# Expert turns of two 64-token tiles become turns of three 32-token tiles, the third from a fifth weight buffer

**Trace summary.** How to read it: one execution, slowest core, us unless ns; L and a number is a source line. 1 busy time by engine, 2 the same in 40 slices (tenths; PEclk the granted TensorE clock), 3 DMA queues, 4 the chain that set the end, 5 groups by cost and what they waited for, 6 DMA issues and landing times.

```text
span 1605.4 us, 22743 instructions
## 1 busy us (share of the span) xinstructions
PE 1459.1 (91%) x9377; PEld 1146.4 (71%) x9377; DVE 924.3 (58%) x1416; ACT 680.1 (42%) x993; POOL 99.2 (6%) x119
## 2 busy tenths in 40 slices
PE   5797786999999989999895899999799998999995
PEld 3774546444444458888894888888788888888885
DVE  2524334331332157876775778876668866688663
ACT  2432341211111145554445555555455555555542
POOL 1001101000000110000000010000100004000001
PEclk7888868999999999999998899999899999999997
DMA  7341267599997045545722245545345554355520
GB/s 294 139 158 55 106 270 314 201 408 422 421 421 327 1 166 202 191 176 210 282 105 79 100 142 185 202 168 200 139 150 205 186 189 177 137 185 201 193 106 27
DMA packets 45579, 314.60 MB, mean 196 GB/s; under 512 B 7011, under 2 KB 7012, under 8 KB 8484
## 3 DMA queue, kind: packets, MB, share of 16 engines
q1 hardware_dynamic: 42464, 307.12, 50.3%
q10 hardware_dynamic: 1476, 4.61, 0.8%
q0 software_dynamic: 1536, 1.42, 0.3%
HBM read 337.24 MB, written 1.05 MB: 211 GB/s over the span
## 4 chain that ended last, share of the span: by engine, by line
PE 85%; DVE 6%; ACT 4%; DMA 2%; issue 1%; POOL 1%; ACTq 0%; POOLq 0%; DVEq 0%; SPq 0%
PE psum L471 31%; PE psum L472 16%; PE psum L877 9%; PE psum L913 4%; PE psum L444 4%; PE psum L446 3%; PE psum L445 3%; PE psum L926 2%; PE psum L853 2%; DVE w_lo L1608 1%; PE psum L662 1%; DMA raw<-in_stream 1%; PE psum L1053 1%; PE psum L541 1%; ACT w_hi L1162 1%
## 5 line engine op out<-in xcount | busy, mean ns | idle before, releaser
L471 PE MATMUL psum<-a_both,w_hi 128*128 128x512 f32 x1408 | 500.1, 400 | 8.2 <-DVE a_both L1655 8.2
L1608 DVE TENSOR_TENSOR w_lo<-raw,w_hi 128x2048 fp32r<-128x2048 f32 x168 | 381.9, 2286 | 135.3 <-ACT w_hi L1162 135.3
L472 PE MATMUL psum<-a_both,w_lo 128*128 128x256 f32 x1408 | 395.5, 281 | 0.0
L1162 ACT ACTIVATE w_hi<-raw 128x2048 fp32r<-128x2048 f32 x168 | 317.0, 1901 | 48.2 <-PE psum L446 45.2
L471 PEld LDWEIGHTS psum<-a_both,w_hi 128*128 128x128 f32 x1408 | 265.3, 188 | 74.6 <-issue 9.8
L472 PEld LDWEIGHTS psum<-a_both,w_lo 128*128 128x128 f32 x1408 | 266.8, 189 | 0.1
L471 PE MATMUL psum<-h_all,w_hi 128*128 128x512 f32 x704 | 244.6, 392 | 0.0
L444 PE MATMUL psum<-a_both,w_hi 128*128 128x256 f32 (+1 forms) x560 | 166.6, 298 | 48.4 <-issue 20.8
L472 PE MATMUL psum<-h_all,w_lo 128*128 128x256 f32 x704 | 196.8, 280 | 0.0
L445 PE MATMUL psum<-a_both,w_hi 128*128 128x256 f32 (+1 forms) x560 | 164.1, 293 | 0.0
L446 PE MATMUL psum<-a_both,w_lo 128*128 128x256 f32 (+1 forms) x560 | 163.9, 293 | 0.0
(11 more groups left out here) (341 smaller groups left out, 1600.0 us busy)
## 6 DMA issues: line engine op xcount, KB each, us to landing
raw<-in_stream SPq DMA_DIRECT2D x191, 1024.0 KB, 4.8
expert_w<-in_experts SPq DMA_DIRECT2D x96, 1024.0 KB, 12.2
arena<-in_bands ACTq DMA_DIRECT2D x1, 3840.0 KB, 13.8
expert_w<-in_taps SPq DMA_DIRECT2D x1, 2048.0 KB, 7.8
arena<-in_x SPq DMA_DIRECT2D x1, 1024.0 KB, 6.1
out<-arena SPq DMA_DIRECT2D x2, 512.0 KB, 2.7
raw<-in_stream SPq DMA_DIRECT2D x1, 768.0 KB, 6.7
raw<-in_stream SPq DMA_DIRECT2D x1, 640.0 KB, 7.2
```

The costliest lines, as they stand in the source:

```text
L471: T_.matmul(bank[b][:, :], wh, x, start=first, stop=False, skip_group_check=True)
L472: return T_.matmul(bank[b][:, 0:T], wl, x[:, 0:T], start=False, stop=last, skip_group_check=True)
L1162: S.activation(w_hi[n % N_SPLIT][:, 0:size], raw[i % N_RAW][:, 0:size], ACT.Copy).then_inc(hi_made.sem, hi_made.up(i))
L1608: V.tensor_tensor(w_lo[n][:, 0:size], raw[i % N_RAW][:, 0:size], w_hi[n][:, 0:size].bitcast(F32), ALU.subtract).then_inc(lo_made.sem, lo_m ...
```

**Timings so far.**

- time, median of 3 (lowest, highest): 1605.71 us (1605.31, 1606.97)
- the profiled execution: its time, its span: 1607.0 us, 1605.4 us
- PE busy in the span: 1459.1 us (91%)
- first `gate_up` begins: 290.96 us
- last `down` before `ffn1_0`: ends at about 581 us
- 240 to 292 us: PE busy 39.02 us, DMA 243 GB/s
- 440 to 534 us: PE busy 94.00 us, DMA 326 GB/s
- 534 to 582 us: PE busy 45.11 us, DMA 44 GB/s
- indirect loads of the further blocks: 8 issues, software queue 0.00 MB from 280 to 590 us

**Task.**

```python
def hier_moe(h, w_group, b_group, w_expert, b_expert, w_gate_e, w_up_e, w_down_e):
    n = h.shape[0]                                   # 256 tokens
    g_logits = h @ w_group + b_group                 # 4 groups
    g_prob = jax.nn.softmax(g_logits, axis=-1)
    g_top, g_idx = lax.top_k(g_prob, 1)
    e_logits = (h @ w_expert + b_expert).reshape(n, 4, 8)
    sel = jnp.broadcast_to(g_idx[:, :, None], (n, 1, 8))
    e_in = jnp.take_along_axis(e_logits, sel, axis=1)[:, 0]
    e_prob = jax.nn.softmax(e_in, axis=-1)
    e_top, e_idx = lax.top_k(e_prob, 2)              # two experts for each token
    w = g_top * e_top / jnp.sum(e_top, axis=-1, keepdims=True)
    gates = one_hot_sum(g_idx * 8 + e_idx, w)        # (256, 32)
    y = jnp.zeros_like(h)
    for e in range(32):                              # w_gate_e, w_up_e 1024x256, w_down_e 256x1024
        a = jax.nn.silu(h @ w_gate_e[e]) * (h @ w_up_e[e])
        y = y + gates[:, e:e + 1] * (a @ w_down_e[e])
    return y
```

**Modification.** Slots become 32 for each expert. A turn is two experts' first 32 tokens in two column tiles of 32 and, from the second turn on, one further block of 32 tokens in a third tile, whose weights the indirect DMA puts in a fifth buffer (gate and up in one issue, down in another, each when the turn before is done with its part). There are 16 turns in all, and the four more pairs are gone. The first set of one-hot products holds turn 0 alone (64 columns), each later one two turns (192 columns), the last one turn (96); each turn does four chunks of the next set, turn 0 all eight.

```diff
-SLOTS = 64
-N_PAIRS = EXPERTS // 2 + 4
-PER_SET = 4
-SET = 2 * PER_SET * SLOTS
+SLOTS = 32
+TURNS = EXPERTS // 2
+TURN = 3 * SLOTS
+SET = 2 * TURN
+LAST_SET = TURNS // 2
...
+        other_w = scratch(PER_BUFFER)
...
+        def chunks_of(p):
+            return [] if set_of(p) == LAST_SET else list(range(KD)) if p == 0 else [
+                4 * ((p - 1) % 2) + n for n in range(4)]
...
+        def weights_of(p):
+            found = []
+            for w in (expert_w[2 * p % 4], expert_w[(2 * p + 1) % 4], other_w):
+                found.append((w[:, 0:2 * SLOT].rearrange("p (k n) -> p k n", k=KD),
+                              w[:, 2 * SLOT:].rearrange("p (k n) -> p k n", k=2)))
+            return found[0:slots_of(p) // SLOTS]
...
-                    for n in range(2):
-                        w = expert_of(2 * p + n)[0]
+                    if k == 0 and p:
+                        T_.wait_ge(other_in[0].sem, other_in[0].at(p))
+                    for n, (w, _) in enumerate(weights_of(p)):
+                        at = slice(c0 + n * SLOTS, c0 + (n + 1) * SLOTS)
                         last = T_.matmul(bank[0][n * SLOTS:(n + 1) * SLOTS, :],
-                                         chosen[g % 2][:, k, c0 + n * SLOTS:c0 + (n + 1) * SLOTS],
-                                         w[:, k, :], start=k == 0, stop=k == KD - 1,
-                                         skip_group_check=True)
+                                         chosen[g % 2][:, k, at], w[:, k, :], start=k == 0,
+                                         stop=k == KD - 1, skip_group_check=True)
...
-            for p in range(N_PAIRS):
+            for p in range(TURNS):
                 gate_up(p)
                 turn_hot(p)
                 if p:
                     combine(p - 1)
                 turn_hidden(p)
...
+                T_.wait_ge(moe.dve.sem, moe.dve.at(("slot_gate", p)))
+                for k in chunks_of(p)[2:] + chunks_of(p)[0:2]:
+                    if k == chunks_of(p)[0]:
+                        T_.wait_ge(moe.act.sem, moe.act.at(("hidden_t", p)))
+                    choose(set_of(p) + 1, k)
                 down(p)
...
+            for p in range(1, TURNS):
+                for part, (rows_, at) in enumerate((("experts_gate_up", slice(0, 2 * SLOT)),
+                                                    ("experts_down", slice(2 * SLOT, 3 * SLOT)))):
+                    if p >= 2:
+                        G.wait_ge(moe.pe.sem, moe.pe.at(("down" if part else "gate_up", p - 1)))
+                    G.indirect_dma_start(
+                        other_w[:, at], None, a[rows_],
+                        bass.IndirectOffsetOnAxis(ap=index_i[:, p - 1:p], axis=0),
+                        bounds_check=EXPERTS * P - 1, oob_is_err=False).then_inc(
+                        other_in[part].sem, other_in[part].up(p, 16))
```

More of the change, by code:

```diff
@@ L64 @@
 C_END = C_STACK + 32
-SLOTS = 64
+SLOTS = 32
 PER_BUFFER = 3 * SLOT
-N_PAIRS = EXPERTS // 2 + 4
-PER_SET = 4
-SETS = N_PAIRS // PER_SET
-LAST_SET = SETS - 1
-SET = 2 * PER_SET * SLOTS
+TURNS = EXPERTS // 2
+TURN = 3 * SLOTS
+SET = 2 * TURN
+LAST_SET = TURNS // 2
+OTHERS = TURNS - 1
+N_SLOT = SLOTS * TURNS
 MARK = 1024.0
@@ L76 @@
 M_SLOT = M_UPPER + P
-M_ROW = M_SLOT + SET
+M_ROW = M_SLOT + N_SLOT
 M_BLOCK = M_ROW + 1
-M_END = M_BLOCK + 8
+M_END = M_BLOCK + TURNS
 REACH = WINDOWS[-1]
@@ L291, in build @@
         moe_c_in, means_in = signal("moe_c_in"), signal("means_in")
-        other_in = [signal(f"other_in{i}") for i in range(4)]
+        other_in = [signal(f"other_in_{part}") for part in ("gate_up", "down")]
         expert_in = [[signal(f"expert_in{i}_{part}") for part in range(3)] for i in range(4)]
@@ L355, in build @@
             scratch(TT).rearrange("p (t n) -> p t n", t=TT) for _ in range(9))
-        slot_gate = scratch(N_PAIRS)
+        slot_gate = scratch(TURNS)
         route_c = var[:, 0:NR]
         TURN_BANK = (5, 7, 6, 0)
-        index_f = scratch(8)
-        with nc.sbuf_tensor("index_i", [P, 8], I32) as index_i:
+        index_f = scratch(TURNS)
+        other_w = scratch(PER_BUFFER)
+        with nc.sbuf_tensor("index_i", [P, TURNS], I32) as index_i:
             pass
@@ L363, in build, with set_of, turns_of, slots_of @@
         upper = moe_c[:, M_UPPER:M_UPPER + P]
-        slot_no = moe_c[:, M_SLOT:M_SLOT + SET]
+        slot_no = moe_c[:, M_SLOT:M_SLOT + N_SLOT]
         row_no = moe_c[:, M_ROW:M_ROW + 1]
[L366 to L371, removed]
+        block_no = moe_c[:, M_BLOCK:M_BLOCK + TURNS]
+        def set_of(p):
+            return (p + 1) // 2
+        def turns_of(g):
+            return [p for p in (2 * g - 1, 2 * g) if 0 <= p < TURNS]
+        def slots_of(p):
+            return TURN if p else 2 * SLOTS
+        def first_slot(p):
+            return (p - 1) % 2 * TURN if p else 0
+        def width(g):
+            return sum(slots_of(p) for p in turns_of(g))
+        def chunk_sum(g, k):
+            b = k // 2 if g == 0 else 4 + k // 2 if g == 1 else k % 4 // 2
+            return bank[b][:, k % 2 * T:k % 2 * T + width(g)]
+        def on_scalar(k):
+            return k % 4 < 2
+        def chunks_of(p):
+            return [] if set_of(p) == LAST_SET else list(range(KD)) if p == 0 else [
+                4 * ((p - 1) % 2) + n for n in range(4)]
+        def last_chunk(p, mine):
+            g = set_of(p) + 1 if p >= 0 else 0
+            return "chosen", g, [k for k in (chunks_of(p) if p >= 0 else range(KD))
+                                 if on_scalar(k) == mine][-1]
+        def weights_of(p):
[4 more added lines that the diff above has]
+            return found[0:slots_of(p) // SLOTS]
         spot[0] = 0
@@ L407, in load_experts @@
                     L.dma_start(expert_w[b][:, part * SLOT:(part + 1) * SLOT],
-                                a["experts"][e * P:(e + 1) * P, part * SLOT:(part + 1) * SLOT]
+                                a["experts_gate_up"][e * P:(e + 1) * P,
+                                                     part * SLOT:(part + 1) * SLOT]
+                                if part < 2 else a["experts_down"][e * P:(e + 1) * P, :]
                                 ).then_inc(expert_in[b][part].sem, expert_in[b][part].up(e, 16))
@@ L417, in sync_program @@
                     load_experts(L)
-                    L.wait_ge(moe.pe.sem, moe.pe.at(("down", N_PAIRS - 2)))
+                    L.wait_ge(moe.pe.sem, moe.pe.at(("down", TURNS - 2)))
                 if i == E["ffn1_0", "unit", 2]:
-                    L.wait_ge(moe.pe.sem, moe.pe.at(("down", N_PAIRS - 1)))
+                    L.wait_ge(moe.pe.sem, moe.pe.at(("down", TURNS - 1)))
                 if i == E["ada", 4, 0]:
@@ L852, in choose @@
                     for t in range(TT):
-                        last = T_.matmul(bank[b][:, :], x[:, t, k * P:(k + 1) * P], hot[:, t, :],
-                                         start=n == 0 and t == 0, stop=n == 1 and t == TT - 1)
+                        last = T_.matmul(chunk_sum(g, k), x[:, t, k * P:(k + 1) * P],
+                                         hot[:, t, 0:width(g)], start=n == 0 and t == 0,
+                                         stop=n == 1 and t == TT - 1)
                 last.then_inc(moe.pe.sem, moe.pe.up(("chosen", g, k)))
-            def before_pair(p, odd):
-                return ("chosen", 0, KD - 2 + odd) if p == 0 else (
-                    "chosen", (p - 1) // PER_SET + 1, 2 * ((p - 1) % PER_SET) + odd)
             def gate_up(p):
[L862 to L868, removed]
+                g, c0 = set_of(p), first_slot(p)
+                T_.wait_ge(moe.act.sem, moe.act.at(last_chunk(p - 1, True)))
+                T_.wait_ge(moe.dve.sem, moe.dve.at(last_chunk(p - 1, False)))
                 for k in range(KD):
@@ L922, in combine @@
                 T_.wait_ge(moe.dve.sem, moe.dve.at(("block_lo", p)))
-                final = p == N_PAIRS - 1
+                r, final = slots_of(p), p == TURNS - 1
                 for m in range(KD):
                     for n, x in enumerate((block_hi, block_lo)):
-                        last = T_.matmul(pair(4 + m // 2)[:, m % 2, :], x[:, m * P:(m + 1) * P],
-                                         turned_hot[p % 2], start=p == 0 and n == 0 and m % 2 == 0,
+                        last = T_.matmul(pair(4 + m // 2)[:, m % 2, :],
+                                         x[0:r, m * P:(m + 1) * P], turned_hot[p % 2][0:r, :],
+                                         start=p == 0 and n == 0 and m % 2 == 0,
                                          stop=final and n == 1, skip_group_check=True)
@@ L934, in tensor_program @@
             for k in range(KD):
[L935 to L944, removed]
-            for p in range(N_PAIRS):
+                if k == 2:
+                    T_.wait_ge(moe.dve.sem, moe.dve.at("logits"))
+                if k == 6:
+                    T_.wait_ge(moe.dve.sem, moe.dve.at("ranks"))
+                choose(0, k)
```

(133 more changed lines are left out.)

78 lines of the change are left out of this document (24 added, 54 removed).

**Outcome.** Faster: a run takes 2.2% less time than it did.

The changed kernel takes 1570.51 us (1569.39 to 1573.04), 35.6 us less than the 1606.13 us of the kernel before beside it; the ratio is 0.978, with an interval of 0.9763 to 0.9797. The spans of the two profiled executions, 1605.4 and 1568.2 us, differ by 37.2 us.

What follows compares the result with a forecast made beforehand. TensorE bounded the expert stage before; transfers would set the pace after. Dropping four pairs (54 us) and an earlier start (5 us) give 59 us, less about 10 for blocks: a 50 us gain, 1556 us, between 1541 and 1584.

Steps and rivals of the forecast that it cites:

- the step that took their removal as a gain of 54 us: End of the expert stage: dropping four further pairs of 13.49 us, bound by TensorE, saves 54 us.
- The pace of the transfers: Expert turns after the change: nearly full transfers set the pace, 15.4 us against a TensorE turn of about 14.8.
- the price of a real block: Each expert with over 32 tokens adds a 3.1 MB block, 7.7 us of transfer that nothing hides.
- its guess of one or two: Blocks holding tokens beyond an expert's first 32: one or two expected, from a mean of 16 tokens and somewhat uneven routing.
- The step put two experts' 6.3 MB at 15.4 us: Weight loads of a turn: 6.3 MB at 409 GB/s, from 389 GB/s and a DMA share of 0.95.
- the 10 us taken off for blocks: Expert stage: one or two blocks with tokens cost about 10 us, leaving a gain of 50 us.
- A third column tile costs almost nothing: Expert matmuls: if a third column tile costs no time, gate_up stays near 6.87 us.
- the older stage with 32-column tiles: Support for the free third tile: 192 records of 823 ns in 33.5 us, 4.7 at once against 2.7 for two tiles.
- The rival in which the tiles do not overlap further: gate_up takes 10.3 us, down half as much again: 78 us lost against 59, 1625 us; only chance given: slower 0.06.
- The sixteen one-hot products of 192 columns: In a turn: should cost about what eight of 512 columns did, 1.83 us.
- The head start of 5 us: Start of the expert stage: the short first set lets turn 0 begin perhaps 5 us sooner.

**Why the prediction was right in sign and within its range, and where its sum was wrong.**

The prediction was 1556 us, between 1541 and 1584, and faster with 0.92. The kernel took 1570.5 us: faster and in the range, but with 35.6 us of gain instead of 50.

**Main cause of the gain.** The four further pairs, 13.49 us of TensorE time each, stood alone at the end of the stage, and the step that took their removal as a gain of 54 us holds. From the last experts' `gate_up` to the next stage the time fell from 76.19 to 21.23 us, 55.0 us. With only these pairs taken out of the old kernel it took 1549.6 instead of 1607.2 us.

**Main cause of the missing part.** From turn 2 on, each `gate_up` waits for an indirect load that moves nothing, since one expert alone has more than 32 tokens. There is one fifth buffer, so the load is issued only when the `gate_up` before is done; it lands about 7.7 us later, and with the issue that makes 8.6 us where TensorE has 7.8 us of other work. From the second to the last of the experts' `gate_up`s the fourteen turns took 14.1 us more than the fourteen pairs before, and TensorE idled for 12.6 us of them, which it did not do there. Without the empty loads the kernel took 1555.3 instead of 1570.5 us. With all of them kept at full width but nothing waiting for them it took 1558.6 us. With the waits kept and the rows cut to 2 KB, so that they landed in 6.6 us, it took 1554.8 us. So it is the wait for a late landing, and not what the empty loads take from the other traffic. The prediction had no term for it: it priced blocks that hold tokens and put empty ones at nothing, without a reason. In the kernel before, the eight empty loads landed in 2.1 us in the median, in a queue with almost no other traffic (65 GB/s over those pairs), and no wait was put down to them.

**The pace of the transfers and the price of a real block were wrong.** One step said that the transfers set the pace once the four pairs are gone, and that a block of 3.1 MB then adds 7.7 us of transfer that nothing hides. The number of blocks was within its guess of one or two: one. But beside the kernel without empty loads, 1555.3 us, one that also leaves this block out took 1555.1 us, and in the traces the second to the last turn differ by 0.8 us. The step put two experts' 6.3 MB at 15.4 us, from a mean rate of 389 GB/s over 292 to 440 us, raised to 409 by its DMA share of 0.95; up to 305.46 us, though, that window has only 156 GB/s. In full flow the queue brought 415 to 421 GB/s, the 6.3 MB in about 15.1 us. Against turns of 14.67 us, which are TensorE's own work, that is 0.4 us too slow, and four full buffers at the start carried the difference until two turns before the end. The block belongs to turn 1 and was loaded in turn 0, when the queue was two thirds idle without it; no run shows the price of a block in a later turn. It was luck that the 10 us taken off for blocks stood where 14 us of unseen waiting came, so the total is nearer than its terms deserve.

**A third column tile costs almost nothing**, as argued from the older stage with 32-column tiles. `gate_up` of three tiles, 48 records, takes 6.88 us in the last turn of the changed kernel and in most turns of the one without empty loads, where 32 records of two tiles took 6.87. In the turns that waited it took about 7.08 us; why is not shown. The rival in which the tiles do not overlap further, 10.3 us and a kernel of 1625 us, did not come about. The Trainium skill, TensorE: Matmul & The Clock Gate, Measured speedup vs the span model, has three column tiles of 32 and 512 columns gain 2.38 times over one after another. The traces here go the same way, with 48 records of 592 ns, 28.4 us in sum, in 6.88 us, but they hold no single tile to put beside that factor. The sixteen one-hot products of 192 columns took 1.79 us against 1.83 for eight of 512, as assumed.

**The head start of 5 us did not come.** The step expected the first turn about 5 us sooner, from the shorter first set. From the last sums ahead of the routing to the first `gate_up` it is 24.7 us in the changed kernel and 24.8 us in the one before (265.00 to 289.74 and 266.19 to 290.96). The shorter first set of one-hot products did save time, 7.04 instead of 9.52 us, though at a granted clock of 0.50, which is the 1.2 GHz level, after TensorE had idled for 13.4 us. But GpSimd now clears the fifth buffer at that moment, and that holds up the routing. The timeline of the changed kernel, DVE and GpSimd:

```profile
265.03 5.22 POOL L2447 MEMSET arena<- 128x6144 f32 x1 [4.03 <-PE psum L564]
...
265.83 0.16 DVE L1658 TENSOR_TENSOR vec<-vec 128x2 f32<-128x2 f32 x1
266.02 4.25 DVE L1660 TENSOR_SCALAR vec<-vec 128x2 f32<-128x2 f32 x1
270.30 0.16 DVE L1663 TENSOR_TENSOR vec<-vec 128x2 f32<-128x2 f32 x1
```

A `tensor_scalar` of two columns, 0.16 us like its neighbours, takes 4.25 us and ends as the memset ends, on the chain that leads to the first `gate_up`. The same instruction takes 4.24 or 4.25 us in the traces of all six kernels with the memset, and 0.17 us in the two without it. No run moved the memset in the changed kernel, so what moving it would give back is not measured. It fits the Trainium skill, SBUF — State Buffer, Who interferes with whom: a `tensor_scalar` can enter a two-port mode, and then it and GpSimd exclude each other for a whole instruction.

**Turn 0 was not in the sum.** It does eight chunks of the next set instead of two, and took 17.76 instead of 14.50 us. Of these 3.3 us, 1.5 are in its `gate_up`, 8.61 instead of 7.09 us: TensorE had idled for 13.4 us before the routing's products, and the granted clock was 0.82 over this `gate_up`, against 1.00 in the kernel before.

**What to carry to other kernels.**

A load that may be empty is not free if something waits for it: what counts is when it may be issued and how long it takes to land behind the other traffic, set against the work in between. Here a landing about 1 us too late in thirteen turns cost more than the one load with data. Narrower rows hid it, and so did a wait only where there is data; a buffer that is free one turn earlier might as well, but no run tried it. Read a transfer rate from a stretch in which the queue was never idle, and put work for GpSimd where no short DVE chain is on the critical path.

**What the runs showed of the hardware.**

An indirect load whose indices all lie past the bound moves nothing and yet takes time to land. With rows of 16 and 8 KB it landed in 8.2 us in the median beside 400 GB/s of other loads, and in 7.8 us beside 415 GB/s where nothing waited for it; with rows of 2 KB in 6.6 us beside 414 GB/s; in the kernel before, with almost no other traffic, one with rows of 24 KB landed in 2.1 us. The difference between 2 KB and 16 KB was the one between not waiting and waiting. What makes a wide one land later is not shown; it left 144 packets in the queue and a narrow one 80. It took little from the others' traffic (415 against 417 GB/s).

The HBM line of the page counts such a load at its full rows: 44.04 MB for fourteen empty blocks of 3.15 MB, 7.34 MB when their rows were 2 KB, and 25.17 MB (337.24 to 312.07) for the eight of the old kernel. The packets say otherwise. They carry 317.8 MB in the changed kernel, whose HBM line says 359.26 MB, and 317.8 MB without the empty loads, where it says 315.22 MB. So this line alone does not show that such a load reads anything.
